# Expert weights multiplied as they land, in fp32, with narrow experts beside each other in the array

**Profiler page.** How to read it: one execution, slowest core, us unless ns; L and a number is a source line. 1 busy time by engine, 2 the same in 40 slices (tenths; PEclk the granted TensorE clock), 3 DMA queues, 4 the chain that set the end, 5 groups by cost and what they waited for, 6 DMA issues and landing times.

```text
span 1626.7 us, 20359 instructions
## 1 busy us (share of the span) xinstructions
PE 1524.4 (94%) x7312; PEld 1216.1 (75%) x7312; DVE 1209.7 (74%) x1654; ACT 896.1 (55%) x1192; POOL 138.6 (9%) x134
## 2 busy tenths in 40 slices
PE   7999999999998999999999999799978989999995
PEld 6787778878786787777878777678767878776653
DVE  5787677676777787767777787664577568999986
ACT  5644665554444544576454443346543557887873
POOL 0471000000000263000000000000000000000000
PEclk9999999999999999999999999999988999999997
DMA  7534334577675444343467666442332547888982
GB/s 300 175 136 156 130 130 139 186 285 276 233 266 220 158 158 153 136 147 106 179 234 272 251 235 263 151 156 104 106 127 94 180 153 259 316 329 316 343 316 87
DMA packets 45302, 323.82 MB, mean 199 GB/s; under 512 B 5266, under 2 KB 5394, under 8 KB 6674
## 3 DMA queue, kind: packets, MB, share of 16 engines
q1 hardware_dynamic: 38304, 278.94, 47.5%
q0 software_dynamic: 4608, 33.56, 5.3%
q10 hardware_dynamic: 2290, 10.02, 1.7%
HBM read 321.45 MB, written 1.05 MB: 198 GB/s over the span
## 4 chain that ended last, share of the span: by engine, by line
PE 49%; issue 30%; DVE 14%; ACT 6%; DMA 0%; ACTq 0%; POOL 0%; DVEq 0%; POOLq 0%
PE PS L201 47%; DVE PR L233 5%; DVE w_lo L222 3%; PE PS L206 2%; ACT w_hi L215 2%; DVE PR L222 1%; ACT S L215 1%; ACT L215 1%; DVE h_lo L222 1%; DVE S L233 1%; DVE S L222 1%; DVE at_lo L222 1%; ACT PR L215 0%; DMA cact<-c 0%; DVE a_lo L233 0%
## 5 line engine op out<-in xcount | busy, mean ns | idle before, releaser
L222 DVE TENSOR_TENSOR w_lo<-stage,w_hi 128x1024 fp32r<-128x1024 f32 x532 | 650.9, 1247 | 277.4 <-ACT w_hi L215 276.3
L215 ACT ACTIVATE w_hi<-stage 128x1024 fp32r<-128x1024 f32 x532 | 553.1, 1055 | 533.0 <-PE PS L201 532.3
L201 PE MATMUL PS<-w_hi,a_hi 128*128 128x512 f32 x1040 | 420.9, 405 | 14.1 <-DVE w_lo L222 6.6
L201 PE MATMUL PS<-w_lo,a_hi 128*128 128x512 f32 x1040 | 408.6, 393 | 0.0
L201 PE MATMUL PS<-w_hi,a_lo 128*128 128x512 f32 x1040 | 408.5, 393 | 0.0
L201 PEld LDWEIGHTS PS<-w_hi,a_hi 128*128 128x128 f32 x1040 | 197.2, 190 | 63.9 <-issue 10.4
L201 PEld LDWEIGHTS PS<-w_hi,a_lo 128*128 128x128 f32 x1040 | 196.8, 189 | 42.9
L201 PEld LDWEIGHTS PS<-w_lo,a_hi 128*128 128x128 f32 x1040 | 197.3, 190 | 39.0 <-issue 1.0
L201 PE MATMUL PS<-w_hi,h_hi 128*128 128x512 f32 (+1 forms) x340 | 139.5, 410 | 7.9 <-DVE w_lo L222 6.9
L201 PE MATMUL PS<-w_lo,h_hi 128*128 128x512 f32 (+1 forms) x340 | 134.7, 396 | 0.0
L263 POOL TENSOR_TENSOR st<-st,mhalf 128x2 f32<-128x2 f32 (+2 forms) x25 | 27.6, 1103 | 1030.1 <-DVE st L229 1029.8
(11 more groups left out here) (254 smaller groups left out, 1856.6 us busy)
## 6 DMA issues: line engine op xcount, KB each, us to landing
stage<-wall SPq DMA_DIRECT2D x170, 1024.0 KB, 4.9
stage<-wexp SPq DMA_DIRECT2D x96, 1024.0 KB, 5.0
PR<-wada POOLq DMA_DIRECT2D x32, 1024.0 KB, 8.7
G<-gate_b ACTq DMA_DIRECT2D x2, 1536.0 KB, 8.7
lsm<-small ACTq DMA_DIRECT2D x3, 563.0 KB, 3.4
X<-x_in ACTq DMA_DIRECT2D x1, 1024.0 KB, 5.1
PR<-rows ACTq DMA_DIRECT2D x1, 1024.0 KB, 4.2
out<-S ACTq DMA_DIRECT2D x2, 512.0 KB, 2.6
```

Of the source, the lines that this page charges most:

```text
L201: ins = self.e.matmul(out, lhsT, rhs, start=start, stop=stop, skip_group_check=True)
L215: self.tell(self.e.activation(out, in_, func, **kw), sem, chain)
L222: self.tell(self.e.tensor_tensor(out, a, b, op), sem, chain)
```

**Starting point.**

| | us |
|---|---|
| median of 3 runs | 1629.94 (1627.29 to 1631.3) |
| profiled execution | 1628.54 |
| its span, first to last instruction | 1626.7 |
| TensorE busy | 1524.4 (94%) |
| VectorE busy | 1209.7 (74%) |
| ScalarE busy | 896.1 (55%) |

**Computes.**

```python
out = jnp.zeros_like(t)                       # t: 256 tokens x 1024
for e in range(N_EXPERTS):                    # 32
    hid = jax.nn.silu(t @ w_gate[e]) * (t @ w_up[e])      # 1024 -> 256, twice
    out = out + combine[:, e:e + 1] * (hid @ w_down[e])   # 256 -> 1024
```

**Change tried.** Weights of experts from position 5 on are not split: TensorE multiplies them in fp32 where they landed, and so are the packs and the hidden values kept in fp32 (`slot_hid`). An up product takes as many array columns as the expert has slots. With 64 slots blocks of the contraction alternate between two halves of the array's columns, with 32 between four quarters; the turn, which multiplies by a matrix of stacked identities, adds them up. With 32 slots the two blocks of a down product lie in two quarters. Two more places, in memory that the experts have free, join the four (`more_stages`, used from the seventh expert unit on). A place is free once TensorE has read it (`direct`, `y_done`) or, for split units as before, once it is split. In expert 4 the steps at places 1 to 3 come one behind the other, before the up product of expert 5. The eviction of y waits for each bank by itself. Some semaphores are merged (`gains_set`, `route_set`).

```diff
-    return {"cols": "pack_lo", "rows": "ot_copied", "weights": "cw_read"}[kind], ...
+    return {"cols": "pack_set", "rows": "ot_copied", "weights": "cw_read"}[kind], ...
+DIRECT = [u for u, (i, part) in enumerate(EXPERT_PARTS, DENSE_UNITS) if i >= WHOLE]
+SPLIT_UNITS = [u for u in range(UNITS) if u not in DIRECT]
+MORE = DENSE_UNITS + 6
+def stage_of(u):
+    return u % STAGES if u < MORE else (4, 5, 0, 1, 2, 3)[(u - MORE) % 6]
...
+        more_stages = [placed(f"stage{n}", [P, UNIT], pr_at, at) for n, at in ((4, 6144), (5, 8192))]
+        def place_free(sp, u):
+            last = LAST_THERE[u]
+            if last is None:
+                if u >= MORE:
+                    sp.wait_ge("norm_lo", 4 * 6)
+            elif last in DIRECT:
+                i, part = EXPERT_PARTS[last - DENSE_UNITS]
+                if part < 2:
+                    sp.wait_ge("direct", 2 * (i - WHOLE) + part + 1)
+                else:
+                    sp.wait_ge("y_done", 2 * (i - WHOLE) + 2)
+            else:
+                sp.wait_ge("hi", 2 * SPLIT_UNITS.index(last) + 2)
+                sp.wait_ge("lo", 2 * SPLIT_UNITS.index(last) + 2)
...
         def steps_act(a, i, place):
-                        a.act(pack_view(n, 2 * k + x, 0), area_view(n, s, x), ACT.Identity, bias=...,
-                              sem="pack_hi" if last else None)
+                        a.act(packs[n % 3][:, 2 * k + x, :], step_area(s, x), ACT.Identity, bias=...,
+                              sem="pack_set" if last else None)
         def steps_dve(v, i, place):
-                if kind == "cols":
-                    v.wait_ge("pack_hi", count_to(s, kind))
-                    for x in range(2):
-                        kt = 2 * k + x
-                        v.stt(pack_view(n, kt, 1), area_view(n, s, x), ..., r32(pack_view(n, kt, 0)), ALU.add,
-                              ALU.subtract, sem="pack_lo" if x else None)
...
         def expert_turn_pe(p, i):
+            p.wait_ge("ex_copied", i - WHOLE + 1)
+            for k in range(4):
+                out_, rows, sem = PS[:, bank, k * c:(k + 1) * c], copied[:, k * P:(k + 1) * P], ...
+                if c == P:
+                    p.turn(out_, rows, ident, sem=sem)
+                else:
+                    p.mm(out_, rows, moe_const("two" if c == 64 else "four"), sem=sem)
+        def up_slots_pe(p, i):
+            c, bank = slots_of(i), product_bank(i)
+            groups = P // c
+            n, r = pack_of(i)
...
+            for part in range(2):
+                u = DENSE_UNITS + EXPERT_PARTS.index((i, part))
+                p.wait_ge(landed(u), 16 * LANDED[u])
+                for j in range(KD // 2):
+                    kt = KD // 2 * part + j
+                    p.wait_ge("pack_set", KD // 2 * n + kt // 2 + 1)
+                    rows = slice(kt % groups * c, kt % groups * c + c)
+                    p.mm(PS[rows, bank, :], packs[n % 3][:, kt, r * c:(r + 1) * c], staged(u)[:, j * W:(j + 1) * W],
+                         kt < groups, kt >= KD - groups, sem="direct" if j == KD // 2 - 1 else None)
+        def down_slots_pe(p, i):
+            p.wait_ge(landed(u), 16 * LANDED[u])
+            p.wait_ge("ex_hid", hidden_before(i + 1))
...
+            p.wait_ge("y_lo", 2 * blocks_before(i))
+            for nh in range(2):
+                for k in range(2):
+                    at_ = 64 * (block_of(i)[1] or 0) + (32 * k if c == 32 else 0)
+                    cols = slice(k * HALF + nh * W, k * HALF + (nh + 1) * W)
+                    p.mm(PS[at_:at_ + c, Y_BANKS[nh], :], slot_hid[:, k, hidden_cols(i)], staged(u)[:, cols], c == 32 or k == 0,
+                         c == 32 or k == 1, sem="y_done" if k else None)
...
         def experts_pe(p):
-                if i + 1 < EXPERTS:
+                if i + 1 < WHOLE:
                     for h, _ in enumerate(up_halves_pe(p, i + 1)):
                         if h < 3:
                             steps_pe(p, i, h + 1)
+                else:
+                    for place in (1, 2, 3):
+                        steps_pe(p, i, place)
+                    if i + 1 < EXPERTS:
+                        up_slots_pe(p, i + 1)
                 block_sums_pe(p, i, False)
                 steps_pe(p, i, 4)
-                expert_down_pe(p, i)
+                if i < WHOLE:
+                    expert_down_pe(p, i)
+                else:
+                    down_slots_pe(p, i)
+                    steps_pe(p, i, 5)
...
         def experts_act(a):
+                if i >= WHOLE:
+                    a.wait_ge("direct", 2 * (i - WHOLE) + 2)
+                    a.act(copied, PS[:, product_bank(i), :], sem="ex_copied")
+                    return
...
-                    a.wait_ge("used", a.half)
                     for nh, bank in enumerate(Y_BANKS):
+                        a.wait_ge("y_done", 2 * (i - WHOLE) + nh + 1)
                         a.act(y_hi[rows, nh * W:(nh + 1) * W], PS[rows, bank, :], scale=..., sem="y_hi")
         def experts_dve(v):
...
-                v.tt(slot_hid[:, 0:2 * c], sg[:, 0, 0:2 * c], PS[:, turn_bank(i), 2 * c:4 * c], ALU.mult, sem="ex_hid")
-                v.copy(h_hi[:, 0:2, cols], both)
-                v.tt(lo, both, r32(h_hi[:, 0:2, cols]), ALU.subtract, sem="hid_lo")
+                v.tt(slot_hid[:, :, hidden_cols(i)], silu, up, ALU.mult, sem="ex_hid")
```

More of the change, by code:

```diff
@@ L2437, in up_halves_pe @@
         def up_halves_pe(p, i):
-            c, bank = slots_of(i), product_bank(i)
+            bank = product_bank(i)
             for h in range(KD // 2):
@@ L2443, in up_halves_pe @@
                     p.wait_ge("norm_lo", 4 * 5 + h + 1)
-                if c:
-                    n, r = pack_of(i)
-                    p.wait_ge("pack_lo", KD // 2 * n + h + 1)
-                    for s in (s for place in range(6) for s in steps_at(i - 2, place)):
-                        p.wait_ge(*step_read(s))
                 half_ready(p)
@@ L2481, in expert_turn_pe @@
             c, bank = slots_of(i), turn_bank(i)
-            if not c or c == P:
-                n = tiles_of(i)
+            if not c:
                 p.wait_ge("ex_hid", hidden_before(i + 1))
                 for k in range(2):
-                    for t in range(n):
-                        p.turn(PS[:, bank, (n * k + t) * P:(n * k + t + 1) * P], eh[:, t, k * P:(k + 1) * P], ident,
-                               sem="hid_turned" if (k, t) == (1, n - 1) else None)
-            else:
-                p.wait_ge("ex_copied", stacked_before(i + 1))
-                for k in range(4):
-                    p.mm(PS[:, bank, k * c:(k + 1) * c], copied[0:2 * c, k * P:(k + 1) * P],
-                         moe_const("two" if c == 64 else "four")[0:2 * c, :], sem="hid_turned" if k == 3 else None)
@@ L2496, in expert_down_pe @@
-        def expert_down_pe(p, i):
+                    for t in range(NT):
+                        p.turn(PS[:, bank, (NT * k + t) * P:(NT * k + t + 1) * P], eh[:, t, k * P:(k + 1) * P], ident,
+                               sem="hid_turned" if k and t else None)
+                return
+            p.wait_ge("ex_copied", i - WHOLE + 1)
+            for k in range(4):
+                out_, rows, sem = PS[:, bank, k * c:(k + 1) * c], copied[:, k * P:(k + 1) * P], "hid_turned" if k == 3 else None
+                if c == P:
+                    p.turn(out_, rows, ident, sem=sem)
+                else:
+                    p.mm(out_, rows, moe_const("two" if c == 64 else "four"), sem=sem)
@@ new lines, in up_slots_pe @@
+        def up_slots_pe(p, i):
+            c, bank = slots_of(i), product_bank(i)
+            groups = P // c
+            n, r = pack_of(i)
+            for s in (s for place in range(6) for s in steps_at(i - 2, place)):
+                p.wait_ge(*step_read(s))
+            for part in range(2):
[7 more added lines that the diff above has]
+                         kt < groups, kt >= KD - groups, sem="direct" if j == KD // 2 - 1 else None)
@@ L2692, in experts_dve @@
                 steps_dve(v, i, 0)
-                if i + 1 < EXPERTS:
-                    for place in (1, 2, 3):
+                for place in (1, 2, 3):
+                    if i + 1 < WHOLE:
                         spent_dve(v)
-                        steps_dve(v, i, place)
+                    steps_dve(v, i, place)
+                if i + 1 < WHOLE:
                     hidden(i + 1)
```

195 lines of the change are left out of this document (75 added, 120 removed).

**Forecast.** TensorE's products were taken to bound the first stages, products plus late-split pauses the 32-slot stage, with transfers its next bound. Terms -0.6 + 6.2 + 4.3 - 29 = -19.1 from 1628.54 gave 1609.4, called 1610, range 1597 to 1627.

**Outcome.** The kernel now needs 1.7% less time.

| | before | after |
|---|---|---|
| median, us | 1630.62 (1627.29 to 1633.12, 4 runs) | 1602.62 (1600.34 to 1605.22, 4 runs) |
| profiled execution, its span | 1628.54, 1626.7 | 1605.22, 1601.5 |
| TensorE busy | 1524.4 | 1505.4 |
| VectorE busy | 1209.7 | 991.4 |
| ScalarE busy | 896.1 | 743.2 |

The ratio of the times is 0.983, 95% interval 0.9805 to 0.9855: 28 us faster, 1.7%. 1610 was predicted, with a range of 1597 to 1627; the time lies in the range, 7 us under the forecast.

The account below looks back on a forecast made before the run.

Parts of the forecast that it names:

- The price of a product: TensorE, 512 columns: a split product costs 0.23 us, an unsplit fp32 one 0.86; three split products 0.69.
- Four groups wholly in parallel: 32-slot products: four column groups run together, 0.86 us for four, taken from full overlap seen for two.
- Rival (a): 32-slot stage: only two of four groups run together, stage 127 to 128 us, time 1622; chance 0.14.
- rival (d): With 512 columns no groups overlap; last two stages take 104 and 195 us, time over 1700; chance 0.04.
- 128 slots: Stage between the borders of experts 5 and 9: 45.7 us becomes 51.9, +6.2, with 1.8 us of pauses.
- 64 slots: Stage between the borders of experts 9 and 17: 77.9 us becomes 82.2, +4.3, with 0.5 us of pauses.
- The down products cannot lie beside each other: 64-slot stage: down products share one column half, four at 0.86 us each, so eight experts gain nothing.
- 32 slots: Stage from expert 17's border: transfers become the bound at 2.67 us per unit; 145.1 us becomes 116, -29.
- the 4 us for late places and half clock: 32-slot stage: 4 us added to 112 for pauses that make a place free late and half clock near the end.
- Up to expert 5: Ahead of expert 5's border: a 2.03 us pause ends (-2.0), expert 4's serial steps cost +1.4; sum -0.6.
- Rival (b): 32-slot stage: rings run at their best rate, steps leave no pauses, TensorE's 103 us bound it; 1600 us, chance 0.11.
- Rival (c): 32-slot stage: pauses for landings bring the lower clock, stage 166 us at three fifths half clock; 1660 us, chance 0.09.

Follow-up runs that it names:

- e6: Against the changed kernel, every unit of weights from expert 19 on brings only the first half of its bytes: 1590.54 us, one run.
- e7: Against the changed kernel, up products with 32 slots use only four of their eight blocks, all weights still brought: 1602.49 us, one run.
- e9: Against the changed kernel, experts 5 to 8 (128 slots) keep split weights, packs and hidden values as before: 1588.38 us.
- e5: Against the changed kernel, both halves of each 64-slot down product lie beside each other in different column halves: 1589.88 us.
- b2: Against the changed kernel, experts 5 to 8 stay split, 64-slot down products lie beside each other, and there are ten staging places: 1573.0 us.
- e1: Against the changed kernel, weights keep four staging places in the expert stages too: 1610.65 us.
- e8: Against the changed kernel, ten staging places from expert 8's down unit on, in place of six: 1592.72 us.
- e2: Against the changed kernel, up products with 32 slots use two column groups beside each other in place of four: 1614.45 us.

**Why the prediction was right, and where it was off.**

**What bounds it: right.** The 128 and 64-slot stages are product time and grew; the 32-slot stage went from late splits to transfers. e6 and e7 show it from both sides.

**The price of a product: right.** e9 holds the split price against the unsplit one in the same place: 6.6 us for the 128-slot stage, where the prediction's products alone gave 6.9 (51.9 less 1.8 of pauses, less 43.2). Its own count of the split stage without pauses, 43.2, is e9's 43.0. (Where it says that the change "pays" with full columns, it means a price: 0.86 us in place of 0.69.) Wrong was its reading that ScalarE reads just behind the product: at expert 9 it reads 1.9 us later, and of the 2.5 us that the prediction called pauses of that stage TensorE had 0.73.

**Four groups wholly in parallel: right** (1.86 us for eight blocks with the change of the array, 1.72 predicted). The pair that the prediction read at 154.96 and 154.97 are the second passes; of the first, one is merged into the row of 154.38. Rival (a) and rival (d) are out; (a) was priced too high, mostly because TensorE's need was (96.0 us and not 103), a little because the count let no product run beside one of another kind.

**128 slots, +3.9 for +6.2** (49.6 for 51.9): mis-sized was the term of 1.8 us of pauses, which are 0. By TensorE's rows it is +5.8, since before's border is late. **64 slots, +2.9 for +4.3** (80.8 for 82.2; by TensorE's rows +1.4): 0.5 of pauses that are 0 as well; the rest, 0.9, I would put down to the array changes, which were over-priced in the next stage, but no run measured them here. "The down products cannot lie beside each other" was wrong as a statement on the chip: with the second bank in the other column half they can, and e5's stage is 11.9 us shorter by it. It holds only for the layout of this change.

**32 slots, -35.5 for -29:** the mechanism is right and the sum has two mis-sized terms. First the transfers. 384 GB/s over 109.6 us are 42.1 MB, 40 units: the 39 that the prediction counted, up to expert 30's down unit, and expert 31's. They took until 1575.7, where the rings go idle, 102.8 us; less one unit of 2.50 us the 39 took some 100.3, in place of 105. The rate of 2.67 us per unit was too slow for the full stretch (420 GB/s, 2.50 us), and too fast for the first 20 us (366 and 378 GB/s), in which places were full and TensorE set the pace. The Trainium skill's 358 GB/s (DMA: Bandwidth & Descriptors, Specifications) is further off still; by it the 40 units would have taken 117 us (estimate from that page), and they took 102.8. What the Trainium skill says elsewhere (HBM Reference, Specifications (TRN2)), about 425 GB/s for a core that streams alone, agrees with the 420 of the trace. Second, the 4 us for late places and half clock. Waits ahead of the last ones cost nothing while the rings stay full: e7 waits 14.6 us for landings, the changed kernel 10.1, and its stage is not longer for it. Half clock did come near the end, 3.4 us of it at 1568.4, worth at most 1.7 us. It is part of the tail: behind its last wait for a landing, which ends at 1568.78, TensorE works to the end without another, and the tail behind the 39 units is 9.3 us where 7.3 and the allowance of 4 made 11.3. (The 2.0 us of eviction in those 7.3 are 1.84 by their own rows, 1602.12 to 1603.96.)

TensorE's need was over-priced too, 103 us for 96.0, which had no effect as it was not the bound: two late experts of e6 take 11.07 us together, where the sum's rates give 12.2 (four products of 1.72, two turns of 1.0, a sum of 1.85, two changes of 0.72). The array changes were counted at 0.72 us per expert; the rows there leave 0.34 for both experts beside products, turns and sum.

**Up to expert 5, +3.3 for -0.6:** the steps behaved as priced. The pause of 2.03 us is gone. From ScalarE's read for expert 4 to that for expert 5 it is 21.5 us (1320.97 to 1342.47) in place of 19.9 (1319.30 to 1339.19): expert 4's serial steps, three waits of 1.07 us among them, cost 1.6 (1.4 predicted). The rest was there before any edited work: ScalarE's read for expert 1 is 3.9 us later in the profiled execution of after (1260.01, 1256.13 before), behind a stretch at half clock that before does not have.

```profile
506.90:513.70 6.80, 6.74 (x20) 5.67 (x21) 2.28 (x3) 0.17 (x1) 0.00 (x0) 0.50 0.44 154
```

So of the profiles' -25.2, about -29 belong to the change, which is what the medians say (-28).

**Rival (b)** came nearest in time (1600): its rate of 417 GB/s was real, its bound (TensorE) was not. **Rival (c)** fell: 0.98 over the stage. The landings come one by one and the waits stay below 1.5 us; the only half clock is 3.4 us at 1568.4. e7 has fourteen waits (14.6 us, the longest 1.5) and 0.97. The Trainium skill (TensorE: Matmul & The Clock Gate, HAM oscillation) tells of bursts of products that fall back to the low clock at every wait for DMA between them; neither the ten waits here nor the fourteen of e7 show that. Half clock cost more elsewhere: 5 us in b2, from a cause that stays open.

**What to carry to other kernels.**

Price a change by stage, with the columns of the array as a resource of their own: unsplit fp32 pays where two or four products share the array (with up and down products sharing it, the 64-slot stage of e5 takes 68.9 us, 77.9 before), and costs where one fills it; the part for full columns is best left undone. Where a stage ends at a transfer, count its bytes at the rate of a stretch with full rings that is long, not at the best short window of a kernel in which the rings are full for 7 us at a time, and give waits ahead of the last landings no price; then staging places, filled while an earlier stage computes, are worth nearly one unit's time each (4.6 us for two in e1's trace, 8.8 for four in e8, at 2.5 us a unit) until TensorE is the bound. And look for freed memory: the buffers of the removed splits were four places.

**What the runs showed of the hardware.**

Products in different column groups overlap across products too, in the order of issue (starts 0.03 us apart in e2), and with fp32 operands four groups cost what one does (1.86 us for two rounds of four). One core drew 418 to 420 GB/s over 70 to 80 us through one queue in transfers of 1 MB, the same with six and with ten places. The granted clock is not read off a pause's length: behind 1.43 us in the changed kernel it was 0.51 for 3.4 us, as the last fence has it, and behind the other nine waits for landings there, one of 1.43 us too, it did not fall. The three waits of 1.07 us at expert 4's steps left it at 1.00 in seven traces, the changed kernel's among them, and were followed by half clock, 6.8 us of it, in e6 and e7. And it can fall without a pause, as behind the weights step of before.

```profile
1568.40:1571.80 3.40, 3.02 (x8) 0.55 (x8) 0.00 (x0) 0.00 (x0) 0.00 (x0) 0.51 1.01 419
```
